# A hybrid decoder layer: pooled products moved ahead in the slot, sample work reordered, w_down quarters at another pace

## The diff under test

The pooling products of a tile (L464) move from behind v and the k filler to directly behind u, and the scaling of the pooled half of mixT on VectorE moves from behind the k filler to behind the head scale, ahead of the state update; in slot 13 that place is the sample's, and the tile's own stays where it was. The bank order follows. In slot 12 the sample's numerators go behind v and their turn behind the tile's own transposes, with ScalarE's and VectorE's parts moved accordingly. In slots 12 and 13 one up group moves from the last place to the one before it. The w_down quarters wait for 1.2 up groups each where they waited for one.

```diff
@@ bank order
-    A_SEQ += ([('g', _n), ('u', _n)] if _in else []) + ([('pool', SAMP)] if _s else []) + ([('q', _n)] if _in else [])
+    A_SEQ += ([('g', _n), ('u', _n)] if _in else []) + [('pool', SAMP if _s else _t)] + ([('q', _n)] if _in else [])
     A_SEQ += ([('out0', SAMP), ('out1', SAMP)] if _s else []) + ([('k', _n), ('v', _n)] if _in else [])
     A_SEQ += [('c0', _t - 3)] if _t in C0_SLOTS else []
-    A_SEQ += [('pool', _t)] + ([('o', _n)] if _in else []) + [('out0', _t), ('out1', _t)]
+    A_SEQ += ([('pool', _t)] if _s else []) + ([('o', _n)] if _in else []) + [('out0', _t), ('out1', _t)]
...
     elif _t < NT - 2:
-        FILL[_t] = {'g': 1, 'u': 1, 'k': 1, 'mh': 0, 'out': 1, 'tr': 1, 'x2': 1}
+        FILL[_t] = {'g': 1, 'u': 1, 'k': 1, 'mh': 0, 'out': 1, 'tr': 2, 'x2': 0}
@@ TensorE
                 if t == S_SLOT:
                     mixh_tr(SAMP)
                     pool_mm(SAMP)
+                else:
+                    pool_mm(t)
...
                 state(t)
...
-                if t == S_SLOT - 1:
-                    sample_num()
...
                 if t == S_SLOT - 1:
-                    sample_turn()
+                    sample_num()
                 if t in C0_SLOTS:
                     sample_c0(t - 3)
                 fill(t, 'k')
-                pool_mm(t)
+                if t == S_SLOT:
+                    pool_mm(t)
                 mixh_tr(t)
+                if t == S_SLOT - 1:
+                    sample_turn()
@@ ScalarE
+                fill(t, 'k')
+                mixt(t)
                 if t == S_SLOT - 1:
                     m_filled('nt', SAMP)
...
                     squares(SAMP, 64, colSw, numX)
-                fill(t, 'k')
-                mixt(t)
@@ VectorE
                 head_scale(t)
-                if t == S_SLOT:
-                    pool_mix(SAMP)
+                pool_mix(SAMP if t == S_SLOT else t)
...
                     mix_heads(t)
+                if t == S_SLOT:
+                    out_add(SAMP, 0)
+                    out_add(SAMP, 1)
+                if n < NT:
+                    k_evict(n)
                 if t == S_SLOT - 1:
                     m_filled('nv', SAMP)
...
-                if t == S_SLOT:
-                    out_add(SAMP, 0)
-                    out_add(SAMP, 1)
-                if n < NT:
-                    k_evict(n)
...
                 fill(t, 'k')
-                pool_mix(t)
+                if t == S_SLOT:
+                    pool_mix(t)
@@ GpSimd
-                        ge.wait_ge(S('u_filled'), M_FIRST[(NT - 2, 'g')] + q - 1)
+                        ge.wait_ge(S('u_filled'), M_FIRST[(NT - 2, 'g')] + 1 + 6 * (q - 2) // 5)
...
-                    w_down_quarters(2, 8)
+                    w_down_quarters(2, 7)
...
-            w_down_quarters(8, 20)
+            w_down_quarters(7, 20)
```

## The computation

```python
def block(x, ...):                 # prompt: 16 meta tokens + 2048; sample: 4 tokens on a carried state
    u, q, k, v, o, ig, lf = rmsnorm(x, norm1) @ w_in            # 1024 -> 2568 columns
    # pooling half: windows 2, 4, 8, 16, one 128-column group each
    pool_out = concat([(window_mean(u_g) - u_g) @ w_pool[g]]) * pool_scale
    # mLSTM half: 4 heads of 128, matrix state C and normaliser n, stabiliser m
    h = (inter * (q @ C0) + (q k^T * decay) @ v) / max(|den|, exp(-m))
    C1 = decay0 * C0 + (ws * k)^T v
    h = rmsnorm_per_head(h) * head_gain * sigmoid(o)
    x = x + concat([pool_out, h]) @ w_out
    x = x + relu(rmsnorm(x, norm2) @ w_up)**2 @ w_down          # 1024 -> 4096 -> 1024
# outputs: rmsnorm(x, norm_f), last 15 pooling rows, and C, n, m of prompt and sample
```

## Where the time went without the edit

| | before |
|---|---|
| device time, three runs | 861.22, 860.14, 887.05 us (median 861.22) |
| the profiled execution | 862.1 us, span of its slowest core 861.0 us |
| spans of the 8 cores | 848.2 to 861.0 us, mean granted clock 0.970 to 0.983 |
| TensorE (matmul) busy | 766.2 us, 89% of the span |
| VectorE, ScalarE, GpSimd busy | 395.8, 357.1, 167.4 us |
| TensorE busy, 170 to 550 us (slots) | 345.33 of 380 us, granted clock 0.98 |
| TensorE busy, 550 to 600 us (seam) | 40.95 of 50 us, granted clock 0.90, DMA share 0.88 |
| TensorE busy, 640 to 861 us (down) | 212.96 of 221 us, granted clock 0.99 |
| chain that ended last | TensorE 74%, DMA 7%, ScalarE 7%, issue 7%, VectorE 5% |

### Profiler output for the unedited kernel

How to read it: one execution, slowest core, us unless ns; L and a number is a source line. 1 busy time by engine, 2 the same in 40 slices (tenths; PEclk the granted TensorE clock), 3 DMA queues, 4 the chain that set the end, 5 groups by cost and what they waited for, 6 DMA issues and landing times.

```text
span 861.0 us, 18907 instructions; the slowest of 8 cores (848.2 to 861.0 us)
## 1 busy us (share of the span) xinstructions
PE 766.2 (89%) x6607; PEld 530.6 (62%) x6659; DVE 395.8 (46%) x899; ACT 357.1 (41%) x884; POOL 167.4 (19%) x227
## 2 busy tenths in 40 slices
PE   2777789999999998999888888879999999999996
PEld 2656567786786786786676656659644444444443
DVE  1556555664665664664663735424222333331212
ACT  3355665656656656656645454423110101010101
POOL 4064432023023023023112033112100101000000
PEclk9898999999999999999999999989999999999999
DMA  8997798243243243241221229989334565544411
GB/s 162 178 175 122 134 173 160 64 113 74 64 112 75 64 117 69 64 121 53 63 100 38 63 62 122 180 167 189 107 121 172 192 248 184 196 158 148 161 59 49
DMA packets 65548, 104.97 MB, mean 122 GB/s; under 512 B 23200, under 2 KB 38496, under 8 KB 63664
## 3 DMA queue, kind: packets, MB, share of 16 engines
q1 hardware_dynamic: 51344, 77.32, 28.4%
q0 software_dynamic: 13824, 26.35, 21.0%
q10 hardware_dynamic: 288, 0.08, 0.1%
HBM read 93.38 MB, written 36.70 MB: 151 GB/s over the span
## 4 chain that ended last, share of the span: by engine, by line
PE 74%; DMA 7%; ACT 7%; issue 7%; DVE 5%; DVEq 0%; ACTq 0%; POOL 0%; SPq 0%; POOLq 0%
PE B L666 27%; PE B L363 20%; PE B L336 9%; PE B L489 7%; DMA aTd<-ast 5%; PE B L347 4%; ACT Dt L680 2%; DMA wk<-w_in 2%; PE B L317 2%; ACT xn L680 1%; ACT rr L680 1%; PE B L325 1%; ACT RB L680 1%; DVE mixT L999 1%; PE B L370 1%
## 5 line engine op out<-in xcount | busy, mean ns | idle before, releaser
L363 PE MATMUL B<-xn2T,wup 128*128 128x256 bf16 x2048 | 241.6, 274 | 9.6 <-ACT rr L680 7.9
L666 PE MATMUL B<-wdn,aTl 128*128 128x512 bf16 (+1 forms) x1066 | 234.9, 379 | 1.4 <-issue 0.3
L363 PEld LDWEIGHTS B<-xn2T,wup 128*128 128x128 bf16 x2048 | 197.6, 98 | 39.9 <-issue 13.2
L666 PEld LDWEIGHTS B<-wdn,aTl 128*128 128x128 bf16 (+1 forms) x1088 | 106.5, 99 | 126.5 <-issue 0.4
L999 DVE TENSOR_TENSOR ast<-rr 128x512 bf16<-128x512 f32 x116 | 91.1, 790 | 137.4 <-ACT rr L680 123.6
L680 ACT ACTIVATE rr<-B 128x512 f32<-128x512 f32 x132 | 78.1, 595 | 143.1 <-PE B L363 136.6
L999 DVE TENSOR_TENSOR xt<-xt,B 128x512 f32<-128x512 f32 (+1 forms) x68 | 46.6, 687 | 196.5 <-PE B L666 149.7
L680 ACT ACTIVATE junk<-xt 128x1024 bf16<-128x1024 f32 (+1 forms) x17 | 18.0, 1057 | 214.5 <-DVE xt L999 214.5
L489 PE MATMUL B<-w_out_sb,mixT 128*128 128x512 bf16 (+1 forms) x258 | 63.9, 395 | 22.9 <-DVE mixT L999 21.2
L489 PEld LDWEIGHTS B<-w_out_sb,mixT 128*128 128x128 bf16 (+1 forms) x272 | 26.7, 102 | 59.2 <-issue 33.0
L1439 POOL TENSOR_SCALAR_AFFINE_SELECT Dt<-Dt 128x512 f32<-128x512 f32 x16 | 10.3, 644 | 245.9 <-ACT Dt L680 228.2
(11 more groups left out here) (222 smaller groups left out, 923.5 us busy)
## 6 DMA issues: line engine op xcount, KB each, us to landing
aTd<-ast SPq DMA_DIRECT2D x56, 256.0 KB, 2.8
aTl<-aTd SPq DMA_DIRECT2D x14, 1024.0 KB, 4.9
xt<-xp SPq DMA_DIRECT2D x16, 512.0 KB, 4.5
wup<-w_up POOLq DMA_DIRECT2D x8, 1024.0 KB, 20.1
wdn<-w_down POOLq DMA_DIRECT2D x32, 256.0 KB, 9.6
yp<-xt SPq DMA_DIRECT2D x16, 512.0 KB, 4.4
x2d<-xt SPq DMA_DIRECT2D x14, 512.0 KB, 3.6
xt<-x2d SPq DMA_DIRECT2D x14, 512.0 KB, 6.1
```

The costliest lines, as they stand in the source:

```text
L363: ins = te.matmul(b[:, hf * 256:(hf + 1) * 256], lhsT=wup[f // 4][:, k, (f % 4) * 128:(f % 4 + 1) * 128], rhs=xn2T[g % 2][:, k, :], start= ...
L666: ins = te.matmul(b[0:rows_, :], lhsT=av[:, f, 0:rows_], rhs=wdn[f // 4][:, f % 4, half * 512:(half + 1) * 512], start=f == 0, stop=f == 31)
```

## A guess before measuring

Prediction: TensorE is nearly back to back, its largest stop the output projection's wait for VectorE's half of mixT; 861.2 - 20.8 + 3.6 + 2 - 3 = 843 us, put at 846 for returning ScalarE waits, range 838 to 855.

## Timing with the edit

The kernel now needs 3.0% less time.

The changed kernel takes 834.51 us (median of 4 runs, 833.13 to 836.09) beside 861.01 us for the kernel before on the same chip: a ratio of 0.9696, 95% interval 0.9674 to 0.9717. It is 26 us faster, 11 us more than the 15 us forecast. The median before counts one execution in a slower state (887.05 us); the ratios, and the times of the experiments, leave such executions out.

What follows compares the result with a forecast made beforehand.

Steps and rivals of the forecast that it cites:

- the sum itself: Whole kernel: 861.2 - 20.8 + 3.6 + 2 - 3 = 843 us, said as 846 as some stops return as waits for ScalarE.
- The pooled half: Output projection, steady slots: its waits for VectorE's half of mixT, 20.8 us in 12 waits of 1.73 us, go.
- margin for ScalarE: Some removed stops return as waits for ScalarE, so 846 us is forecast where the terms sum to 843.
- nearly the whole comes free: Output projection: without VectorE's half TensorE goes straight on, freeing nearly all 20.8 us, judged from one slot's recorded ends.
- The k products wait for the scaling: K products, which reuse the scaling's PSUM bank: a new wait of about 0.3 us in 12 slots, 3.6 us.
- The rival outcome: K products wait all 1.73 us in 12 slots, last w_down quarter 3 us late: 864 us; no separate chance given.
- The sample's state products wait for the late eviction of k: Sample's eight state products: VectorE evicts k 0.68 us later and they need that bank, an estimated 2 us lost.
- The seam: ScalarE and VectorE hold TensorE 5.7 us once while w_down loads crowd stores; slower quarters save perhaps 3 us.
- the last load would still come in time: Last w_down quarter, issued at 597.0, goes out some 9 us later, still about in time for its use.

## Review

### Why the prediction was wrong

The direction was right and the size was not: 846 us with a range of 838 to 855 was forecast, from 861; the kernel takes 834.5. The gain is the sum of stops of TensorE that ended in several places: by the cores' medians 8.1 us in slot 12, 7.1 us in the steady slots 3 to 10, 7.0 us between slot 15 and the down projection (the seam), and 7.3 us in slots 0 to 2, 11 and 13. The forecast priced one kind of stop too high, halved a second, and gave slot 12's no price at all.

- **Left out: slot 12 and the up group.** The step that failed is the sum itself: it had no term for moving the sample's numerators behind v, nor for moving one up group to the place before. Slot 12 went from 35.4 to 27.3 us, 8.1 us. TensorE stood there for 2.7 us ahead of the sample's numerators, whose PSUM bank VectorE's state update had yet to drain; for 2.8 us ahead of the output projection; and for 1.4 us ahead of the second transposes. All three stops are gone, and with them, on seven of the eight cores, a drop of the granted clock (0.95 over the slot on core 0, 1.00 after) that had cost 1.3 us more there. With the sample's part alone moved the kernel took 854.2 us beside 861.3 and slot 12 took 29.6 us; with the up group alone, 855.9 us and 33.9 us. By their ratios to the kernel before, these two parts are worth 12 us together, the size of the whole miss of 11.5 us; the two errors below, 3 us too much and 3.6 us too little, nearly cancel, by luck. The rows were there: the list of TensorE's waits before, from which the forecast took its largest line, names the 2.7 us stop at the sample's products a few lines below.

- **The pooled half: right mechanism, oversized.** The forecast freed 20.8 us in 12 stops of 1.73 us and gave back 5.6 of them, and 3 more as a margin for ScalarE. The stop for VectorE did vanish, but with this part alone the kernel took 852.6 us, 9 us less. A steady slot gained 0.89 us: of a stop of 1.79 us, 0.49 stayed ahead of the projection and 0.33 came back at the k products. The step that failed is "nearly the whole comes free". ScalarE's half of mixT is then the last input: the projection never started sooner than 0.57 us behind its recorded end, and in the median steady slot that end lay only 0.20 us ahead of the o products' end. With that half put ahead of ScalarE's relu the gap was gone, the slots fell from 31.25 to 30.81 us and the kernel took 831.2 us. The forecast compared recorded ends in a single slot, the one with the most room: ScalarE's half ended 0.75 us ahead of the o products there, 0.38 us in the median of slots 3 to 10. Its margin for ScalarE was right in kind. In slot 12 the part brought nothing alone: the projection waited for ScalarE, which came to its half only behind the sample's squares, and the stops stayed at 6.7 us of 6.9. The slot grew from 35.4 to 36.8 us with a lower granted clock, 0.91.

- **The k products wait for the scaling: right.** 0.3 us a slot was forecast. The k products start 2.11 us behind q in the median steady slot where they started 1.78 us behind it before, 0.33 us later; with the scaling put ahead of the gate rows it is 1.78 again, and the slots fell by 0.26 us. The rival outcome, in which k waits for all of the 1.73 us and nothing is gained, did not come.

- **The sample's state products wait for the late eviction of k: wrong, and small.** 2 us were forecast; among TensorE's waits in the changed kernel there is none at these products.

- **The seam: right mechanism, half its size.** 3 us were forecast, from one stop of 5.7 us. With the pace of the w_down loads alone changed the kernel took 854.4 us, by the ratio 6.6 us less, and the stretch from slot 15 to the down projection went from 65.7 to 60.0 us. What held TensorE was VectorE, waiting for the stores of the squared activations to free its buffers: 12.4 us as the median of the cores before, 5.1 with the slower loads. In the whole change that stretch fell by 7.0 us: TensorE's idle time in it went from 7.6 to 2.8 us, and its matmul time by the other 2.2 us, with a granted clock of 0.95 before and 0.99 after. The forecast looked at TensorE's longest stop and not at VectorE's waits behind it, nor at the clock. That the last load would still come in time was right: it now goes out 8 us ahead of the down projection, which does not wait.

In numbers: forecast for the pooled half, the sample with the up group, and the seam 12, 0 and 3 us; measured alone 8.9, 12.2 and 6.6.

Two pages of the Trainium skill bear on this. The Trainium skill's "TensorE: Matmul & The Clock Gate" (section "Part 1: The HAM clock gate") says that the array gets half or all of its clock pulses, by how busy the engine has been. The trace agrees: in slot 12 before, behind the stop of 2.8 us, the granted clock over 461.2 to 463.2 us was 0.50 (1.2 GHz), and the 16 matmuls of the projection took 5.02 us; after the change they took 3.78 us at 1.00 (2.4 GHz). The Trainium skill's "DMA: Bandwidth & Descriptors" (section "Issuing engines are not separate DMA queues") says that transfers started by different engines run on the same 16 DMA engines. The runs agree as far as they go: the w_down loads go out from GpSimd and the stores from SyncE, and a slower pace of the loads alone cut VectorE's wait for the stores from 12.4 to 5.1 us.

### What to carry to other kernels

Price every part of a change by the stops in its own stretch, the rare slot that runs once included: one odd slot of 16 held as much here (8.1 us) as eight steady ones (7.1 us). When a late input is taken away, measure where the next one ends, in more slots than one and with the lag from a recorded end to the start of what waits for it, before counting the whole wait as gained; and where an engine waits for another, look at what that other one waits for, such as a store slowed by loads that are not urgent.

### What the runs showed of the hardware

- The longer stops lowered TensorE's clock on some cores and not on others; the regular ones of the steady slots did not. Slots 3 to 10 of the kernel before, with one stop of about 1.7 us each, ran at a granted clock of 1.00 on all cores (slot 7 on core 0: 30.0 us of matmul time in 32.1). Slot 11, with one of 2.0 us, ran at 0.95 on four cores and at 1.00 on four (33.7 and 32.1 us). Slot 12, with stops of 2.7, 2.8 and 1.4 us, ran at 0.91 or 0.95 on seven cores and at 1.00 on core 4. (Values between are means over stretches at 2.4 and at 1.2 GHz.) On core 0 the products behind the 2.8 us stop took 1.2 us more for it (5.02 against 3.78 us).
- A recorded end is not the moment at which a waiting engine can go on: the projection's first product started at the earliest 0.57 us behind the recorded end of ScalarE's 128x512 copy (51 of 64 steady slots of the changed kernel), and 0.46 us behind that of VectorE's scaling before the change (62 of 64).
- A wait that the profile puts down to "issue" (0.37 us ahead of the projection in the median steady slot) ended with another engine after all: ScalarE's copy had ended 0.20 us ahead of the engine's last product. It went away when the copy was put 0.5 us earlier and ended 0.69 us ahead.
